# Convolution taps of the first mixer dealt out anew among TensorE, VectorE and GpSimd

## The edit

GpSimd, which did only transfers before, takes taps 8 to 30 of tiles 0 and 1 (46 of them): for each tap one product for each tile into a scratch tile, then one sum of both tiles (128 x 512). It begins behind the first gated product. VectorE keeps taps 0 to 7 of these tiles, takes all taps of tiles 2 and 3, and taps 26 to 30 of tiles 4 and 5; TensorE keeps taps 0 to 25 of tiles 4 and 5. VectorE adds GpSimd's sum at step 4 of the attention and TensorE's bank at step 6. The channel sum takes the tiles in another order.

```diff
-TAP_GROUPS = [(j, 4) for j in range(0, CONV_TAPS, 4)]
-PE_TAPS = 4
-TAP_GROUPS += [(j, 2) for j in range(0, PE_TAPS, 4)]
+PE_TAPS, FIRST_TAPS = 26, 8
+POOL_STEPS = 3 * (CONV_TAPS - FIRST_TAPS) - 1
+TAP_GROUPS = [(j, 4) for j in range(0, PE_TAPS, 4)]
...
+        pool_sum, pool_product = area(8704, 2, TOK), xn[:, 1, 512:1024].rearrange("p (t n) -> p t n", t=2)
...
+            pool.wait_ge(glu_done, 1)
+            done = 0
+            for j in range(FIRST_TAPS, CONV_TAPS):
+                dst = pool_sum if j == FIRST_TAPS else pool_product
+                for t in range(2):
+                    if t == 0 and done > 2:
+                        pool.wait_ge(pool_taps, done)
+                    at = G_DW + 6 * j + t
+                    pool.tensor_scalar(dst[:, t, :], conv_in[:, t, j:j + TOK], cols[:, at:at + 1], None,
+                                       ALU.mult).then_inc(pool_taps, 1)
+                    done += 1
+                if j > FIRST_TAPS:
+                    pool.wait_ge(pool_taps, done)
+                    pool.tensor_tensor(pool_sum, pool_sum, pool_product, ALU.add).then_inc(pool_taps, 1)
+                    done += 1
...
-            for i, (sem_, count) in enumerate(((tap_done, 2 * CONV_TAPS), (conv_ready, 1), (conv_ready, 2))):
+            for i, (sem_, count) in enumerate(((conv_ready, 1), (tap_done, 2 * (FIRST_TAPS + CONV_TAPS)), (conv_ready, 2))):
                 pe.wait_ge(sem_, count)
-                for ct in ((0, 1), (4, 5), (2, 3))[i]:
-                    mm = pe.matmul(ps[6][:, 0:TOK], ones, conv_out[:, ct, :], start=ct == 0, stop=ct == 3)
+                for ct in (2 * i, 2 * i + 1):
+                    mm = pe.matmul(ps[6][:, 0:TOK], ones, conv_out[:, ct, :], start=ct == 0, stop=ct == 5)
...
-            taps_left = [(first + t, j) for first, j0 in ((0, 0), (2, PE_TAPS)) for j in range(j0, CONV_TAPS) for t in range(2)]
+            taps_left = [(first + t, j) 
+                         for first, taps in ((0, range(FIRST_TAPS)), (2, range(CONV_TAPS)), (4, range(PE_TAPS, CONV_TAPS)))
+                         for j in taps for t in range(2)]
...
             def taps_beside(step):
 
+                tap((8, 8, len(taps_left))[min(step, 2)])
                 if step == 4:
-                    dve.wait_ge(diag_used, len([1 for _, tile in TAP_GROUPS if tile == 4]))
-                    for t in range(2):
-                        ins_ = dve.tensor_scalar(conv_out[:, 4 + t, :], linear_bank(c0 + 7)[:, t * TOK:t * TOK + TOK],
-                                                 cols[:, G_DWB + 4 + t:G_DWB + 5 + t], None, ALU.add)
-                    ins_.then_inc(conv_ready, 1)
-                tap((16, 16, 14, 4, len(taps_left))[min(step, 4)])
-                if step == 4:
+                    dve.wait_ge(pool_taps, POOL_STEPS)
+                    dve.tensor_tensor(conv_out[:, 0:2, :], conv_out[:, 0:2, :], pool_sum, ALU.add).then_inc(conv_ready, 1)
+                if step == 6:
                     dve.wait_ge(diag_used, len(TAP_GROUPS))
                     dve.wait_ge(tap_done, n_taps)
-                    dve.tensor_tensor(conv_out[:, 2:4, :], conv_out[:, 2:4, :],
-                                      linear_bank(c0 + 6)[:, :].rearrange("p (t n) -> p t n", t=2), ALU.add).then_inc(conv_ready, 1)
+                    dve.tensor_tensor(conv_out[:, 4:6, :], conv_out[:, 4:6, :],
+                                      linear_bank(c0 + 7)[:, :].rearrange("p (t n) -> p t n", t=2), ALU.add).then_inc(conv_ready, 1)
```

More of the change, by code:

```diff
@@ L306, in build @@
             "hhi_ready", "hlo_ready")]
+        pool_taps = sem("pool_taps")
         sig_ready, conv_ready, csum_done, cmu_ready, cent_ready, csq_ready, cms_ready, crt_ready, cn_ready, \
@@ L553, in _ @@
             pool.dma_start(mem2_a, ins["mem_2"][0].rearrange("(t p) d -> p t d", p=P)).then_inc(in_mem2, 16)
+            pool.wait_ge(glu_done, 1)
[13 more added lines that the diff above has]
+                    done += 1
+            assert done == POOL_STEPS
         @block.tensor
@@ L1087, in tap_group @@
                 j0, tile = TAP_GROUPS[g]
-                last = min(CONV_TAPS if tile == 4 else PE_TAPS, CONV_TAPS) - 1
+                last = PE_TAPS - 1
                 pe.wait_ge(diag_ready, g + 1)
-                for j in range(j0, min(j0 + 4, CONV_TAPS)):
+                for j in range(j0, min(j0 + 4, PE_TAPS)):
                     for t in range(2):
@@ L1199, in _ @@
             head_sums()
-            tap_bank = {4: linear_bank(c0 + 7), 2: linear_bank(c0 + 6)}
+            tap_bank = {4: linear_bank(c0 + 7)}
             pe.wait_ge(evac_v, evac_count[c0 + 5][1])
@@ L1211, in _ @@
             pe.wait_ge(hn_ready, n["hs"])
-            pe.wait_ge(evac_v, evac_count[c0 + 6][1])
-            pe.matmul(tap_bank[2][:, :], zeros[:, 0:P], zeros[:, :], start=True, stop=False, skip_group_check=True)
             attend([memory_head(0, head) for head in range(4)], taps_beside)
-            for i, (sem_, count) in enumerate(((tap_done, 2 * CONV_TAPS), (conv_ready, 1), (conv_ready, 2))):
+            for i, (sem_, count) in enumerate(((conv_ready, 1), (tap_done, 2 * (FIRST_TAPS + CONV_TAPS)), (conv_ready, 2))):
                 pe.wait_ge(sem_, count)
-                for ct in ((0, 1), (4, 5), (2, 3))[i]:
-                    mm = pe.matmul(ps[6][:, 0:TOK], ones, conv_out[:, ct, :], start=ct == 0, stop=ct == 3)
+                for ct in (2 * i, 2 * i + 1):
+                    mm = pe.matmul(ps[6][:, 0:TOK], ones, conv_out[:, ct, :], start=ct == 0, stop=ct == 5)
             mm.then_inc(csum_done, 1)
@@ L1667, in diagonals @@
                 j0, tile = TAP_GROUPS[g]
-                for j in range(min(4, CONV_TAPS - j0)):
+                for j in range(min(4, PE_TAPS - j0)):
                     for t in range(2):
@@ L2386, in tap @@
                     w_j = cols[:, G_DW + 6 * j + ct:G_DW + 6 * j + ct + 1]
-                    if j == (0, PE_TAPS)[ct // 2]:
+                    if j == (0, 0, PE_TAPS)[ct // 2]:
                         ins_ = dve.tensor_scalar(conv_out[:, ct, :], conv_in[:, ct, j:j + TOK], w_j,
```

## The computation

```python
def conformer_conv(u, dw_kernel, dw_bias, ln_g, ln_b):
    a, gate = jnp.split(u, 2, axis=-1)
    h = a * jax.nn.sigmoid(gate)
    h = lax.conv_general_dilated(h, dw_kernel.astype(h.dtype), window_strides=(1,),
                                 padding=[(CONV_WIDTH - 1, 0)],
                                 dimension_numbers=('NWC', 'WIO', 'NWC'),
                                 feature_group_count=CONV_CH) + dw_bias
    return jax.nn.silu(layer_norm_2(h, ln_g, ln_b))
...
        mem_out = memory_attention_2(q_mem, rms_norm_2(mem, mem_norm_g[layer]), w_mem_kv[layer],
                                   mem_q_norm_g[layer], mem_k_norm_g[layer])
        h = h + jnp.concatenate([primary, mem_out], axis=-1) @ w_o[layer]
```

## Baseline

| what | before |
|---|---|
| time, median of 3 | 1746.76 us |
| the profiled execution: time, span | 1760.03 us, 1758.2 us |
| TensorE matmul busy | 1641.0 us (93%) |
| VectorE busy | 963.0 us (55%) |
| ScalarE busy | 713.8 us (41%) |
| GpSimd busy | 15.8 us (1%) |
| taps on TensorE (line 1092) | 140 matmul instructions, 957.9 to 994.9 us |
| taps on VectorE (line 2392) | 112 instructions, 929.5 to 999.8 us |

### Profiler output for the unedited kernel

One profiled execution on the slowest core, in us unless ns is written; L12 is line 12 of the kernel. 1 busy time (PEld: TensorE's weight loads), 2 busy tenths in 40 slices (PEclk: granted clock), 3 DMA queues, 4 the chain that ended last, 5 costly groups with the idle time before them and its releaser, 6 DMA issues.

```text
span 1758.2 us, 30851 instructions
## 1 busy us (share of the span) xinstructions
PE 1641.0 (93%) x12647; PEld 1329.3 (76%) x12647; DVE 963.0 (55%) x1677; ACT 713.8 (41%) x1108; POOL 15.8 (1%) x31
## 2 busy tenths in 40 slices
PE   7999999878788887999999999999999999999999
PEld 6998866555455554888879778888788898578887
DVE  4876451111111110766768876766776676457676
ACT  5555451001100100544555664445444455345443
POOL 2000000000000000000000000000000000000000
PEclk9999999999999999999999999999999999699999
DMA  9744479999999999756545036545555643035560
GB/s 298 225 165 143 161 305 428 429 428 429 429 428 429 428 428 408 235 172 214 181 142 179 1 124 210 190 169 182 176 188 170 215 144 120 24 113 184 182 214 24
DMA packets 167999, 409.54 MB, mean 233 GB/s; under 512 B 5367, under 2 KB 137614, under 8 KB 155644
## 3 DMA queue, kind: packets, MB, share of 16 engines
q1 hardware_dynamic: 166064, 404.54, 61.6%
q0 software_dynamic: 1632, 4.01, 0.8%
q10 hardware_dynamic: 236, 0.06, 0.0%
HBM read 407.54 MB, written 1.05 MB: 232 GB/s over the span
## 4 chain that ended last, share of the span: by engine, by line
PE 69%; DMA 20%; DVE 6%; ACT 4%; issue 1%; SPq 0%; ACTq 0%; DVEq 0%
PE bank L1111 18%; DMA odd_expert<-in_w_up_dram 15%; PE bank L562 9%; PE bank L563 9%; PE bank L564 9%; PE bank L1115 9%; DMA odd_expert<-in_w_gate_dram 5%; PE bank L922 3%; PE bank L715 2%; DVE wlo L1802 2%; PE bank L689 2%; PE bank L1092 2%; ACT whi L1320 1%; PE bank L947 1%; DVE x L1840 1%
## 5 line engine op out<-in xcount | busy, mean ns | idle before, releaser
L1111 PE MATMUL bank<-x,whi 128*128 128x512 f32 x1408 | 356.5, 393 | 1.2 <-DVE x L1840 0.9
L1111 PEld LDWEIGHTS bank<-x,whi 128*128 128x128 f32 x1408 | 256.1, 189 | 50.7 <-issue 2.0
L2336 DVE TENSOR_TENSOR wlo<-raw,whi 128x2048 fp32r<-128x2048 f32 x120 | 271.5, 2290 | 32.6 <-ACT whi L1637 27.2
L1637 ACT ACTIVATE whi<-raw 128x2048 fp32r<-128x2048 f32 x120 | 225.4, 1913 | 57.9 <-PE bank L564 57.9
L1115 PEld LDWEIGHTS bank<-x,wlo 128*128 128x128 f32 x1408 | 193.8, 191 | 13.4
L1115 PE MATMUL bank<-x,wlo 128*128 128x256 f32 x1408 | 200.9, 283 | 0.0
L1802 DVE TENSOR_TENSOR wlo<-raw,whi 128x2048 fp32r<-128x2048 f32 x67 | 152.7, 2289 | 66.2 <-ACT whi L1320 65.5
L1320 ACT ACTIVATE whi<-raw 128x2048 fp32r<-128x2048 f32 x67 | 126.8, 1907 | 37.2 <-PE bank L564 32.1
L562 PE MATMUL bank<-whi,hh_hi 128*128 128x512 f32 x352 | 138.3, 393 | 3.0 <-DVE hh_lo L2321 2.9
L563 PE MATMUL bank<-whi,hh_lo 128*128 128x512 f32 x352 | 137.7, 391 | 0.0
L564 PE MATMUL bank<-wlo,hh_hi 128*128 128x512 f32 x352 | 137.2, 390 | 0.0
(11 more groups left out here) (339 smaller groups left out, 2338.6 us busy)
## 6 DMA issues: line engine op xcount, KB each, us to landing
raw<-in_ffn_w_gate_dram SPq DMA_DIRECT2D x44, 1024.0 KB, 5.4
raw<-in_ffn_w_up_dram SPq DMA_DIRECT2D x44, 1024.0 KB, 6.5
raw<-in_ffn_w_down_dram SPq DMA_DIRECT2D x44, 1024.0 KB, 6.2
raw<-in_w_gate_dram SPq DMA_DIRECT2D x16, 2048.0 KB, 20.8
raw<-in_w_up_dram SPq DMA_DIRECT2D x16, 2048.0 KB, 24.1
raw<-in_w_down_dram SPq DMA_DIRECT2D x16, 2048.0 KB, 24.3
odd_expert<-in_w_gate_dram SPq DMA_DIRECT2D x16, 2048.0 KB, 26.3
odd_expert<-in_w_up_dram SPq DMA_DIRECT2D x16, 2048.0 KB, 26.4
```

The lines of the kernel that those rows point to most:

```text
L1111: pe.matmul(bank[:, :], hi[:, k, :], x_both[x][:, k, :, :].rearrange("p b n -> p (b n)"), start=k == 0, stop=False, skip_group_check=True)
L1637: act.activation(whi[:, c0_ % SPLIT, :], raw[:, c0_ % RAW, :], ACT.Copy).then_inc(hi_ready, 1)
L2336: dve.tensor_tensor(wlo[:, c0_ % SPLIT, :], raw[:, c0_ % RAW, :], whi[:, c0_ % SPLIT, :].bitcast(F32), ALU.subtract).then_inc(lo_ready, 1)
```

## Forecast, written ahead of the run

The prediction took TensorE's gapless work in the attention to bound the kernel: 8.0 us of tap matmuls removed, less 3 to 4 us for latency and VectorE's 16 early taps, gains 4 to 5 us, giving 1742 us, range 1736 to 1757.

## Measured

Slower: a run takes 0.79% more time than it did.

The changed kernel takes 1764.37 us (median of 12 runs, 1762.46 to 1766.7) against 1746.56 us (12 runs): 17.8 us more by the medians (1.0%); the ratio estimated from all executions is 1.0079, with a 95% interval of 1.0055 to 1.0102. The change made the kernel slower, clear of noise, and the time lies above the 1757 us at which the range ended. In some executions of the kernel before and of the experiments, a stretch near 1,500 us, far behind the change, runs at a lower granted clock (0.62 from 1500 to 1550 us in the profiled execution before, span 1758.2 us) and adds some 8 to 15 us, so what follows compares the length of the stage and not the spans or the medians.

A forecast was written before the change was run, and what follows sets the result against it.

The forecast's parts named there:

- The forecast of a gain: Whole kernel: 4 to 5 us gained through fewer TensorE taps in the attention; faster given 0.45.
- the holdup: GpSimd's operations and VectorE's taps hold each other up, about 10 us too much, 1757 us; chance about 0.35.
- The 1742 us: Predicted time of the whole kernel, with a gain of 4 to 5 us and no stopping of VectorE by GpSimd.
- 32 us of stopping: GpSimd's 46 products and 22 sums stop VectorE for 32 us, priced at VectorE's 0.37 and 0.69 us.
- the 11.3 us that VectorE saves: VectorE does 88 taps in place of 116: 28 times 0.404 us, 11.3 us less.
- some 10 us of idle and unaffected VectorE time: VectorE time set against GpSimd's 32 us of stopping, beside the 11.3 us saved, leaving about 10 us too much.
- The gain without the holdup: Attention: 8.0 us off TensorE's chain, less 3 to 4 us, leaves a gain of 4 to 5 us.
- 8.0 us of TensorE's taps: Attention: 36 of 140 tap matmuls leave TensorE's bounding chain, at 0.222 us each, 8.0 us.
- 3 to 4 us off: Attention: deduction from the 8.0 us for less softmax-latency filler and 16 VectorE taps ahead of the last head's maximum.
- GpSimd's own time: 46 products and 22 sums last 32 us at VectorE's times, 64 us at twice that, ending around when needed.

## Review

### Why the prediction was wrong

**The main cause of the loss is that GpSimd's instructions that read SBUF stop VectorE's taps.** With GpSimd's products and sums in place, the stretch from the first gated product to the channel sum takes 89.63 us; with the same program but GpSimd stopped after its first two products, 71.32 us. These 18.3 us, less the 1.35 us that the new split gains by itself, are the 17.0 us by which the stage grew; the whole kernel lost 17.8. Eight taps on VectorE take 5.91 us in the first case and 3.25 in the second.

**The forecast of a gain took the holdup for the less likely case.** The 1742 us left out that GpSimd's instructions could stop VectorE's, so this term of the sum stood at nothing. The prediction gave that case a chance of 0.35 and priced it at 1757 us; it was the outcome, at 1764. The Trainium skill (SBUF — State Buffer, Who interferes with whom) states it: a VectorE instruction with two SBUF inputs contends with a GpSimd instruction that reads SBUF, not with one that only writes. The traces agree: beside GpSimd fills eight taps took 3.25 us, as alone; beside GpSimd sums, 11.31 us. The profile before could not show this, since GpSimd did no arithmetic there.

**The price of the holdup had the stops right and the idle time wrong.** The prediction took 32 us of stopping, from VectorE's own times for the same shapes, and set against them the 11.3 us that VectorE saves and some 10 us of idle and unaffected VectorE time; that left 10 us too much. Measured over the stage, VectorE's 131 instructions were busy for 57.64 us with GpSimd stopped and for 84.76 beside it: 27.1 us of stopping. VectorE saved 67.86 - 57.64 = 10.2 us against the kernel before. But there was no idle time to take up any of the rest: VectorE was idle for 4.8 us of the stage before the change and for 4.9 us after it. So 27.1 - 10.2 = 16.9 us came through, and the stage grew by 17.0. The term that failed is the 10 us: about 5 us of the 32 did not come about, and the idle time gave nothing. That the 32 us came so near was luck in part, since a sum of 128x512 stops VectorE for 1.0 us and a product of 128x256 for 0.22, and not for the 0.69 and 0.37 us assumed; the errors cancel.

More than half of the loss (9.6 us) fell into the linear part, where VectorE's taps, and the low parts of the weights that stand behind them, hold up TensorE; the prediction looked at the attention alone.

**The gain without the holdup was too large: 4 to 5 us predicted, 1.35 measured.** The prediction took 8.0 us of TensorE's taps and then 3 to 4 us off, for the softmax latency and for VectorE's 16 taps ahead of the last head's maximum. With GpSimd stopped the stage was only 1.35 us shorter than before the change, so taking 3 to 4 us off was too little. The 16 taps are a good part of it: with 8 of them moved behind that maximum, the stage fell by another 3.1 us, to 68.22 us, 4.45 us below the kernel before the change. With all 16 in front, TensorE stood idle for 4.4 us and then had the last two heads to finish, 6.24 us at a granted clock of 0.55; with eight moved, 2.42 us at 1.00 were left.

**GpSimd's own time was put too low: 32 to 64 us predicted, 86.9 measured.** A product took 0.97 us where VectorE's takes 0.37, 2.6 times; a sum 1.27, 1.8 times. The last step, with VectorE standing still for most of it, took 1016.64 - 1013.37 = 3.27 us; 22 such steps and the first two products make 74 us. The Trainium skill (GPSIMD Engine Reference, Performance versus the Vector engine) has 1.96 times for a two-input add of 2048 elements; the sum agrees well enough with its 1.8. But this lateness was not what cost the time: VectorE waited 2.99 us for the total, while TensorE was still busy with the attention up to the channel sum. With the total unused the stage was 5.0 us shorter, but GpSimd's sums were then shorter by 5.1 us in all, and VectorE was stopped for 5.4 us less. The lateness might have mattered had VectorE not been held up, which no run tests: with GpSimd stopped, VectorE wanted the total 66 us behind the first gated product, sooner than the 74 us that GpSimd needs by itself would allow.

### What to carry to other kernels

Elementwise work moved to GpSimd beside a busy VectorE is not free: count each GpSimd instruction that reads SBUF as a stop of VectorE's instructions with SBUF operands, 1.0 us for a sum of 128x512 and 0.22 for a product of 128x256 here, and subtract only idle time that VectorE's rows show in that stage (here under 5 of 73 us). Two products and one sum for two taps make VectorE lose up to (2 x 0.22 + 1.0) / 2 = 0.72 us for each tap that would have cost it 0.40 itself, so it loses more than it is spared. When taps or other filler are dealt out between the steps of a chain, see that none stands in front of an instruction that the other engine waits for.

### What the runs showed of the hardware

The stop is shorter than the span of the GpSimd instruction in the profile: with GpSimd doing products alone (0.97 us each) the longest tap took 0.70 us in place of 0.48, and with sums alone (1.3 us each) the typical tap took 1.48 us, so the stops are 0.22 and 1.0 us. The Trainium skill (SBUF — State Buffer, SBUF: two separate sides) says that the loser is blocked for the whole instruction; by these runs it is so only for a part of it, if the whole instruction is what the profile shows as its span. That this part is the time in which GpSimd reads fits the fills, which stopped no tap, but was not measured by itself.

GpSimd waits too: a pair of products that took 1.95 us took 6.14 us while VectorE ran two-input instructions of 2.28 us. With sums back to back the two engines took turns, one tap for one sum.

Fills by GpSimd left two-input taps alone, but lengthened VectorE's one-input copy of 128x512 from 0.43 to 0.75 us.

Waiting for VectorE also cost TensorE speed, by its granted clock. Where the attention begins, before and after the change:

```profile
962.15:966.27 4.12, 4.12 (x21) 3.44 (x21) 4.09 (x12) 1.88 (x7) 0.00 (x0) 1.00 0.00 0
...
961.00:972.76 11.76, 3.62 (x17) 3.05 (x18) 11.69 (x20) 2.54 (x9) 11.21 (x10) 0.90 0.56 178
972.76:979.06 6.30, 6.30 (x21) 5.09 (x21) 6.26 (x13) 0.00 (x0) 6.04 (x6) 0.64 0.00 0
```

Behind a stretch in which it was busy for 3.62 of 11.76 us, TensorE did its first step and 16 tap matmuls in 6.30 us at a granted clock of 0.64, and before the change in 4.12 us at 1.00: 2.2 of the 17.0 us by which the stage grew. In the changed kernel TensorE's granted clock was 1.00 (2.4 GHz) from 988 to 997 us, with the engine busy throughout, and 0.50 (1.2 GHz) from 1010 to 1013.7, behind 13 us in which it was busy for 4.46; the last eight matmuls of the attention then took 2.41 us, before the change 1.77.
